# Layer input in two layouts: the norm's factors spread by a product of ones with a diagonal, in place of turning x on TensorE

## Chip, cores and metric

The kernel runs on one core of a Trainium2 chip. The metric is the device time of one execution in microseconds, the median of several. Names of engines: PE is TensorE, DVE is VectorE, ACT is ScalarE, POOL is GpSimd, SP is the engine whose queue issues most DMAs.

## What is computed

One layer of an encoder block on x of 1024 tokens by 1024 features, all in float32:

```python
h = rms_norm(x, norm_mix_g[l])                      # x * rsqrt(mean(x*x) + eps) * g
proj = jnp.einsum('bsd,de->bse', h, w_in[l])        # 28 tiles of 128 columns, and 8 gate columns
a_q, a_k, a_v, d_qkv, d_z, d_beta, d_alpha = jnp.split(proj, splits, axis=-1)
# group A: chunked band softmax attention; group B: gated DeltaNet with a causal convolution
mix = jnp.concatenate([a_out, d_out], axis=-1)
x = x + jnp.einsum('bse,ed->bsd', mix, w_out[l])
h = rms_norm(x, norm_ffn_g[l])
x = x + jnp.einsum('bsf,fd->bsd', jax.nn.silu(gate) * up, w_down[l])   # gate, up from h
```

This case is about the first two lines: the norm of x and the start of the projection.

## The kernel before

Every engine has a program of its own, written out by hand, and waits on semaphores. All large products are made in a split form: a float32 operand is a rounded part (hi) and the rest (lo), and hi times hi, hi times lo and lo times hi are summed in PSUM.

**Input stage.** x comes in eight tiles of 128 tokens (XIN, tokens on the partitions, issued by SP at line 697). For the projection it is needed with the features on the partitions. For token tile m the steps are:

1. ACT sums the squares (line 343) and takes the root (line 345), norm_stats, "stats".
2. DVE takes the reciprocal (line 356) and scales the row tile (line 360) into XN, two buffers, norm_scale, "scale".
3. PE turns it with 8 transposes of 128x128 into two banks of PSUM (line 377), norm_turn.
4. ACT copies the two banks as hi into HT (line 350), norm_hi, "hi".
5. DVE subtracts hi from the banks and writes lo into HT (line 368), norm_lo, "lo".

The orders of these steps on ACT and DVE are the lists INP_NORM_ACT and INP_NORM_DVE (lines 573 to 576). DVE goes scale 0, scale 1, lo 0, lo 1, scale 2, scale 3, lo 2, lo 3, and after tile 4 mixes the scale of tiles 6 and 7 with lo of tiles 4 and 5. DVE also fills the row EXT behind scale 1 (line 1781).

**PE in this stage** (lines 2346 to 2369). After 24 transposes of the identity, the turns of tiles 0 and 1 and 16 more transposes, it goes through four token quarters of 256 tokens. For each it makes the 8 gate columns (gate_columns, line 405, 16 products), then the turns of the next two token tiles, then tile 0 of the projection (columns_unit, line 392, 24 products). Both wait for lo of the quarter's second tile. After the fourth quarter, tiles 1 to 27 of the projection follow with all tokens at once, 48 products of 512 columns each, in project.

**Weights.** Each tile of weights ("unit", 512 KB) is loaded by SP (line 311) into one of two buffers, and POOL splits it in three steps (unit_split): the gain is multiplied in (line 319), hi is rounded (line 323), lo is subtracted (line 325). POOL does the gate columns first (gate_split), then unit 1, which is tile 0 of the projection, once XN of two tiles is written, and unit 2, which is tile 1, once XN of all eight is.

**SP's order** in the stage: x0, x1, unit 1, x2 to x7, nine small loads, and then unit 2 after the gate columns are split, and so on, each unit after the split of the one two before it.

Of the kernel before, what the change touches and what calls it, by code (L numbers as in the profile page):

```python
# [15 lines left out]
F32 = mybir.dt.float32  # L16
# [142 lines left out]
def hymba_block(nc, x, gate_cols, units, gain_mix, gain_q, gain_k, bias_rev, gain_att, conv_w, a_log, dt_bias,  # L159
                gain_dn, gain_ffn, w_gate, w_up, w_down, bias_ext, bias_rows, kept, hidden, down_t, gate_table, blocks, solved, solved_t, pre, out):  # L160
    with ExitStack() as ctx:
# [59 lines left out]
        with ExitStack() as stack:  # L221
# [52 lines left out]
        XN = PROJ[:, 17:19, :]  # L274
# [15 lines left out]
        small_in, gain_mix_in = sem("small_in"), sem("gain_mix_in")  # L290
        x_in = [sem(f"x_in{m}") for m in range(NT)]
        ext_in, ext_filled, ext_out = sem("ext_in"), sem("ext_filled"), sem("ext_out")
        bias_in = [sem(f"bias_in{pair}") for pair in range(NPAIR)]
# [4 lines left out]
        nrm = {w: {n: sem(f"norm_{w}_{n}") for n in  # L298
                   ("ssq", "root", "rstd", "xn", "turned", "hi", "lo")} for w in ("inp", "ffn")}
# [30 lines left out]
        def gate_split(pool):  # L330

            pool.wait_ge(gain_mix_in, 16)
# [20 lines left out]

        def norm_scale(dve, w, src, gain_bc, xn, m):
# [4 lines left out]
            if gain_bc is None:  # L359
                dve.tensor_scalar(xn[:, m % 2, :], src, rstd[:, m:m + 1], None, ALU.mult).then_inc(nrm[w]["xn"], 1)  # L360
            else:
                dve.scalar_tensor_tensor(out=xn[:, m % 2, :], in0=src, scalar=rstd[:, m:m + 1],
                                         in1=gain_bc, op0=ALU.mult, op1=ALU.mult).then_inc(nrm[w]["xn"], 1)
# [90 lines left out]
        ab_in = [sem(f"down_raw_in{i}") for i in range(RAWS)]  # L454
# [113 lines left out]
        def osum_bank(m):  # L568
# [7 lines left out]
        INP_NORM_DVE = [("scale", 0), ("scale", 1), ("lo", 0), ("lo", 1), ("scale", 2), ("scale", 3), ("lo", 2), ("lo", 3),  # L576
                        ("scale", 4), ("scale", 5), ("lo", 4), ("scale", 6), ("lo", 5), ("scale", 7), ("lo", 6), ("lo", 7)]
# [17 lines left out]
        with nc.Block() as block:  # L595
# [99 lines left out]
            def _(sp):  # L695
                for m in range(NT):
                    sp.dma_start(XIN[:, m, :], x[m * P:(m + 1) * P, :]).then_inc(x_in[m], 16)
                    if m == 1:
                        unit_dma(sp, 1, 1)
                for half in range(2):  # L700
                    sp.dma_start(gq_col[half * 64:(half + 1) * 64, :], gain_q).then_inc(small_in, 16)
                    sp.dma_start(gk_col[half * 64:(half + 1) * 64, :], gain_k).then_inc(small_in, 16)
# [5 lines left out]
                for j in range(2, U_OUT):  # L708
# [1837 lines left out]
```

## Time and profile before

| | us |
|---|---|
| median of 3 runs | 1279.91 |
| lowest and highest | 1278.64, 1280.67 |
| the profiled execution | 1279.22 |
| its span | 1277.3 |
| PE busy in the span | 1259.2 (99%) |
| POOL busy | 769.7 |
| DVE busy | 750.7 |
| ACT busy | 585.5 |

The span is the part of the execution between its first and its last instruction. In the rows below, times are microseconds from its start, and a line such as L360 is a line of the kernel. An entry with x24 is a run of 24 instructions of the same kind, shown by its start and its length. PE records of one product overlap, since products are pipelined. In square brackets stand the idle time of the engine before the entry and what ended it.

### The profile page before, as it was taken

To read this page: it belongs to the slowest core of one execution; us is meant where nothing else is said; L and a number is where in the kernel's file an instruction comes from. 1 tells how busy PE (TensorE), PEld (TensorE's weight loads), DVE (VectorE), ACT (ScalarE), POOL (GpSimd) and SP (SyncE) were. 2 spreads that over 40 slices of the span, in tenths; PEclk is the share of its full clock that TensorE was granted. 3 is DMA by queue.
4 is the path that set the end of the run, shared out by engine and by line. 5 is a ranking of instruction groups with operands and counts; after the bars stand their busy time and mean duration, and the time that the engine had idled before them with its cause. 6 is when DMAs were issued, how large, how long until landed. Compare 5 with 4: busy or idle time off the path is not lost.

```text
span 1277.3 us, 18239 instructions
## 1 busy us (share of the span) xinstructions
PE 1259.2 (99%) x6892; PEld 1056.4 (83%) x6892; DVE 750.7 (59%) x1031; ACT 585.5 (46%) x941; POOL 769.7 (60%) x523
## 2 busy tenths in 40 slices
PE   8999999999999999999999999999999999999998
PEld 7888888888887889888887888888888888888887
DVE  5565656846927767743687665565654566445452
ACT  6587645653137765652452333333333324544441
POOL 4354567764526563552258996889877875655541
DMA  5721355531135015532213355443244427985663
GB/s 185 252 63 35 92 148 143 138 108 50 35 64 176 3 45 185 182 136 109 73 51 115 155 208 190 178 161 142 117 161 190 189 110 268 315 296 182 202 194 147
DMA packets 83806, 184.86 MB, mean 145 GB/s; under 512 B 20920, under 2 KB 33280, under 8 KB 76680
## 3 DMA queue, kind: packets, MB, share of 16 engines
q1 hardware_dynamic: 78000, 179.96, 41.6%
q10 hardware_dynamic: 5720, 3.74, 1.0%
q8 instruction: 56, 0.92, 0.3%
q14 instruction: 30, 0.25, 0.1%
HBM read 129.31 MB, written 56.98 MB: 146 GB/s over the span
## 4 chain that ended last, share of the span: by engine, by line
PE 87%; DVE 5%; ACT 3%; issue 2%; POOL 2%; DMA 1%; ACTq 0%; DVEq 0%
PE ps L2301 29%; PE ps L392 23%; PE ps L2326 16%; PE ps L415 6%; PE ps L2104 2%; PE ps L2138 1%; PE ps L2126 1%; PE ps L2067 1%; PE ps L2084 1%; DVE SX L1864 1%; PE ps L377 1%; POOL WR L868 1%; PE ps L2207 1%; PE ps L2092 1%; ACT L1146 1%
## 5 line engine op out<-in xcount | busy, mean ns | idle before, releaser
L392 PE MATMUL ps<-HT,SPLIT 128*128 128x512 f32 (+1 forms) x1392 | 317.6, 385 | 0.0
L392 PEld LDWEIGHTS ps<-HT,SPLIT 128*128 128x128 f32 x1392 | 252.7, 188 | 49.3
L2326 PE MATMUL ps<-S,HI 128*128 128x512 f32 x616 | 189.8, 389 | 0.0
L1053 POOL TENSOR_TENSOR S<-RAB,S 128x512 fp32r<-128x512 f32 x77 | 107.6, 1401 | 90.7 <-ACT S L1226 90.4
L2326 PEld LDWEIGHTS ps<-S,HI 128*128 128x128 f32 x616 | 115.6, 188 | 24.1
L2301 PE MATMUL ps<-S,WR 128*128 128x512 f32 x516 | 120.5, 390 | 0.4 <-POOL WR L868 0.4
L2326 PE MATMUL ps<-S,LO 128*128 128x512 f32 x308 | 120.0, 389 | 0.0
L1742 DVE TENSOR_TENSOR LO<-RAB,HI 128x512 fp32r<-128x512 f32 x77 | 66.8, 878 | 90.3 <-ACT HI L1223 90.3
L2301 PE MATMUL ps<-HI,WR 128*128 128x512 f32 x360 | 115.1, 390 | 0.2 <-POOL WR L868 0.2
L2301 PEld LDWEIGHTS ps<-S,WR 128*128 128x128 f32 x516 | 96.8, 188 | 20.8 <-POOL WR L868 0.8
L2301 PE MATMUL ps<-HI,WX 128*128 128x512 f32 x344 | 112.8, 390 | 0.7 <-ACT UV L1191 0.7
L323 POOL CAST SPLIT<-RAW 128x1024 fp32r<-128x1024 f32 x30 | 32.4, 1080 | 109.0 <-PE ps L392 108.6
L1223 ACT ACTIVATE HI<-RAB 128x512 fp32r<-128x512 f32 x77 | 48.8, 633 | 105.1 <-PE ps L2326 64.6
L998 POOL TENSOR_TENSOR SX<-SX,row_inv 128x1280 f32<-128x1280 f32 (+4 forms) x32 | 57.9, 1813 | 50.6 <-DVE row_inv L1876 50.4
L2301 PEld LDWEIGHTS ps<-HI,WR 128*128 128x128 f32 x360 | 67.6, 188 | 14.6 <-POOL WR L868 0.6
L868 POOL TENSOR_TENSOR WX<-RAWU,WX 128x512 fp32r<-128x512 f32 x34 | 44.0, 1307 | 54.1 <-ACT WX L1181 54.1
L2301 PEld LDWEIGHTS ps<-HI,WX 128*128 128x128 f32 x344 | 64.6, 188 | 14.5 <-issue 1.1
L325 POOL TENSOR_TENSOR SPLIT<-RAW,SPLIT 128x1024 fp32r<-128x1024 f32 x30 | 73.5, 2449 | 2.4
L2301 PE MATMUL ps<-LO,WR 128*128 128x512 f32 x180 | 70.1, 390 | 0.0
L319 POOL TENSOR_TENSOR RAW<-RAW,gain_mix_col 128x1024 f32<-128x1024 f32 x28 | 56.3, 2010 | 22.6 <-DVE PROJ L360 12.1
L2326 PEld LDWEIGHTS ps<-S,LO 128*128 128x128 f32 x308 | 57.8, 188 | 11.9
L2301 PE MATMUL ps<-LO,WX 128*128 128x512 f32 x172 | 67.0, 389 | 0.0
(289 smaller groups left out, 2553.8 us busy)
## 6 DMA issues: line engine op xcount, KB each, us to landing
hidden<-HB SPq DMA_DIRECT2D x11, 1792.0 KB, 6.6
RAB<-hidden SPq DMA_DIRECT2D x77, 256.0 KB, 3.1
RAW<-units SPq DMA_DIRECT2D x36, 512.0 KB, 4.0
RAWG<-w_gate SPq DMA_DIRECT2D x11, 1024.0 KB, 10.8
RAWU<-w_up SPq DMA_DIRECT2D x11, 1024.0 KB, 4.9
RAWD<-w_down SPq DMA_DIRECT2D x11, 1024.0 KB, 8.8
down_t<-RAWD SPq DMA_DIRECT2D x11, 1024.0 KB, 3.9
RAB<-down_t SPq DMA_DIRECT2D x44, 256.0 KB, 3.5
```

Of the source, the lines that this page charges most:

```text
L319: pool.tensor_tensor(blocks_of, blocks_of, gain_mix_col[:, :].unsqueeze(2).to_broadcast([P, KT, P]), ALU.mult).then_inc(hi_done, 1)
L323: pool.tensor_copy(dst[:, 0, :], RAW[:, slot, :]).then_inc(hi_done, 1)
L325: pool.tensor_tensor(dst[:, 1, :], RAW[:, slot, :], dst[:, 0, :].bitcast(F32), ALU.subtract).then_inc(split_done, 1)
L392: mm = pe.matmul(ps[:, bank + a // HALF, a % HALF:a % HALF + width], w, right[other][:, k, a:a + width], start=(k == order[0] and part == ...
L415: mm = pe.matmul(ps[:, bank + dh, :], left(part), unit[:, other, dh * HALF:(dh + 1) * HALF], start=(first and part == 0 and other == 0), s ...
L868: pool.tensor_tensor(weights(n)[:, 1, :], weight_whole(p, u, i), weights(n)[:, 0, :].bitcast(F32), ALU.subtract).then_inc(F["lo"], 1)
L998: pool.tensor_tensor(both, both, row_inv[:, i:i + 2].unsqueeze(2).to_broadcast([P, 2, n]), ALU.mult).then_inc(A["scaled"], 2)
L1053: pool.tensor_tensor(down_b(q, 1), RAB[:, q % RAWS, 1, :], down_b(q, 0).bitcast(F32), ALU.subtract).then_inc(R["b_lo"], 1)
L1223: act.activation(down_a(q, 0), RAB[:, q % RAWS, 0, :], ACT.Copy).then_inc(R["hi"], 1)
L1742: dve.tensor_tensor(down_a(q, 1), RAB[:, q % RAWS, 0, :], down_a(q, 0).bitcast(F32), ALU.subtract).then_inc(R["a_lo"], 1)
L2301: mm = pe.matmul(ps[:, bank, :], weights(n)[:, part, k * P:(k + 1) * P], left_block(i, other, k), start=(i in (1, 5, 6, 7 if p else 4) and ...
L2326: mm = pe.matmul(ps[:, bank + t, :], down_a(q, part)[:, t * P:(t + 1) * P], down_b(q, other), start=(p == 0 and i in (1, 6, 5, 7) and part ...
```

## The change

x is given to the kernel a second time, arranged by the host as x_t: for each tile of 128 tokens the features lie on the partitions. Per token tile, the steps are now:

- SP loads both layouts, in the order x0, x1, xT0, xT1, unit 1, x2, x3, xT2, xT3, unit 2 (after the split of the gate columns), x4, x5, xT4, xT5, x6, x7, xT6, xT7.
- ACT sums the squares and takes the root from the row tile, as before.
- DVE takes the reciprocal and multiplies the identity by it, a diagonal of 128 columns (inp_diag, "diag").
- PE multiplies a square of ones with the diagonal: every partition then holds the factors of the 128 tokens as a row (inp_spread).
- DVE multiplies the turned tile, in SBUF, by that row, from PSUM, for all eight blocks of features (inp_scale, "scale").
- ACT copies it as hi (inp_hi), and DVE subtracts (inp_lo), now from SBUF.

The turns of the input on PE and XN are gone. The orders of ACT and of the quarters are the same. POOL's waits for XN are waits for two diagonals and for all eight scalings. The filling of EXT moves behind diagonal 7.

```diff
--- before
+++ after
@@ -271,7 +271,8 @@
         gate_raw = RAW[:, 0, 0:KT * NGATE].rearrange("p (k c) -> p k c", c=NGATE)
-        XN = PROJ[:, 17:19, :]
+        XT = PROJ[:, 1:1 + NT, :].rearrange("p m (k c) -> p m k c", c=P)
+        RDIAG = PROJ[:, 17:19, 0:P]
         JUNK = PROJ[:, 16, :]
@@ -287,16 +288,16 @@
 
-        small_in, gain_mix_in = sem("small_in"), sem("gain_mix_in")
+        small_in, gain_mix_in = sem("small_in"), sem("gain_mix_and_ext_in")
         x_in = [sem(f"x_in{m}") for m in range(NT)]
-        ext_in, ext_filled, ext_out = sem("ext_in"), sem("ext_filled"), sem("ext_out")
-        bias_in = [sem(f"bias_in{pair}") for pair in range(NPAIR)]
+        ext_filled, ext_out = sem("ext_filled"), sem("ext_out")
+        bias_in = [sem(f"xt_then_bias_in{pair}") for pair in range(NPAIR)]
         out_stored = sem("out_stored")
...
         hi_done, split_done, unit_used = sem("hi_done"), sem("split_done"), sem("unit_used")
-        nrm = {w: {n: sem(f"norm_{w}_{n}") for n in
-                   ("ssq", "root", "rstd", "xn", "turned", "hi", "lo")} for w in ("inp", "ffn")}
+        nrm = {"inp": {n: sem(f"norm_inp_{n}") for n in ("ssq", "root", "rstd", "diag", "spread", "scaled", "hi", "lo")},
+               "ffn": {n: sem(f"norm_ffn_{n}") for n in ("ssq", "root", "rstd", "xn", "turned", "hi", "lo")}}
         conv_first, conv_tap = sem("conv_first"), sem("conv_tap")
@@ -329,7 +330,7 @@
 
-            pool.wait_ge(gain_mix_in, 16)
+            pool.wait_ge(gain_mix_in, 32)
             pool.wait_ge(raw_in[0], 16)
@@ -351,16 +352,47 @@
 
+        def inp_diag(dve, m):
+
+            dve.wait_ge(nrm["inp"]["root"], m + 1)
+            dve.reciprocal(rstd[:, m:m + 1], ssq[:, m:m + 1]).then_inc(nrm["inp"]["rstd"], 1)
+            dve.wait_ge(nrm["inp"]["rstd"], m + 1)
+            ge(dve, nrm["inp"]["spread"], m - 1)
+            dve.tensor_scalar(RDIAG[:, m % 2, :], ident[:, :], rstd[:, m:m + 1], None, ALU.mult).then_inc(nrm["inp"]["diag"], 1)
+
+        def inp_spread(pe, m):
+
+            pe.wait_ge(nrm["inp"]["diag"], m + 1)
+            ge(pe, nrm["inp"]["scaled"], m - 1)
+            pe.matmul(ps[:, m % 2, 0:P], ones[:, :], RDIAG[:, m % 2, :],
+                      start=True, stop=True).then_inc(nrm["inp"]["spread"], 1)
+
+        def inp_scale(dve, m):
+
+            dve.wait_ge(xt_in[m], 16)
+            dve.wait_ge(nrm["inp"]["spread"], m + 1)
+            dve.tensor_tensor(XT[:, m, :, :], XT[:, m, :, :],
+                              ps[:, m % 2, 0:P].unsqueeze(1).to_broadcast([P, KT, P]),
+                              ALU.mult).then_inc(nrm["inp"]["scaled"], 1)
+
+        def inp_hi(act, m):
+
+            act.wait_ge(nrm["inp"]["scaled"], m + 1)
+            act.activation(HT[:, 0, :, tokens(m)], XT[:, m, :, :], ACT.Copy).then_inc(nrm["inp"]["hi"], 1)
+
+        def inp_lo(dve, m):
+
+            dve.wait_ge(nrm["inp"]["hi"], m + 1)
+            dve.tensor_tensor(HT[:, 1, :, tokens(m)], XT[:, m, :, :], HT[:, 0, :, tokens(m)].bitcast(F32),
+                              ALU.subtract).then_inc(nrm["inp"]["lo"], 1)
+
         def norm_scale(dve, w, src, gain_bc, xn, m):
...
             ge(dve, nrm[w]["turned"], m - 1)
-            if gain_bc is None:
-                dve.tensor_scalar(xn[:, m % 2, :], src, rstd[:, m:m + 1], None, ALU.mult).then_inc(nrm[w]["xn"], 1)
-            else:
-                dve.scalar_tensor_tensor(out=xn[:, m % 2, :], in0=src, scalar=rstd[:, m:m + 1],
-                                         in1=gain_bc, op0=ALU.mult, op1=ALU.mult).then_inc(nrm[w]["xn"], 1)
+            dve.scalar_tensor_tensor(out=xn[:, m % 2, :], in0=src, scalar=rstd[:, m:m + 1],
+                                     in1=gain_bc, op0=ALU.mult, op1=ALU.mult).then_inc(nrm[w]["xn"], 1)
 
@@ -451,7 +483,8 @@
         R = {n: sem("down_" + n) for n in ("hi", "a_lo", "b_lo", "block", "done", "copied", "x", "x_in")}
-        ab_in = [sem(f"down_raw_in{i}") for i in range(RAWS)]
+        ab_in = [sem(f"xt_then_down_raw_in{i}") for i in range(RAWS)]
+        xt_in = bias_in + ab_in
 
@@ -573,8 +606,13 @@
                         ("stats", 4), ("stats", 5), ("hi", 4), ("stats", 6), ("hi", 5), ("stats", 7), ("hi", 6), ("hi", 7)]
-        INP_NORM_DVE = [("scale", 0), ("scale", 1), ("lo", 0), ("lo", 1), ("scale", 2), ("scale", 3), ("lo", 2), ("lo", 3),
-                        ("scale", 4), ("scale", 5), ("lo", 4), ("scale", 6), ("lo", 5), ("scale", 7), ("lo", 6), ("lo", 7)]
+        INP_NORM_DVE = [("diag", 0), ("diag", 1), ("scale", 0), ("scale", 1), ("lo", 0), ("lo", 1),
+                        ("diag", 2), ("diag", 3), ("scale", 2), ("scale", 3), ("lo", 2), ("lo", 3),
+                        ("diag", 4), ("diag", 5), ("scale", 4), ("scale", 5), ("lo", 4), ("diag", 6), ("lo", 5), ("diag", 7),
+                        ("scale", 6), ("scale", 7), ("lo", 6), ("lo", 7)]
+        FIRST_UNITS = [("gates", 0), ("spread", 1), ("tile_0", 0), ("gates", 1), ("spread", 2), ("tile_0", 1),
+                       ("gates", 2), ("spread", 3), ("tile_0", 2), ("gates", 3), ("tile_0", 3)]
+        GATE_BANK = 4
         FFN_NORM_ACT = [("stats", 0), ("stats", 1), ("stats", 2), ("stats", 3), ("cast", 0), ("part", 0), ("part", 1),
@@ -693,10 +731,16 @@
             def _(sp):
-                for m in range(NT):
-                    sp.dma_start(XIN[:, m, :], x[m * P:(m + 1) * P, :]).then_inc(x_in[m], 16)
-                    if m == 1:
+                for pair in range(NT // 2):
+                    for m in (2 * pair, 2 * pair + 1):
+                        sp.dma_start(XIN[:, m, :], x[m * P:(m + 1) * P, :]).then_inc(x_in[m], 16)
+                    for m in (2 * pair, 2 * pair + 1):
+                        sp.dma_start(XT[:, m, :, :], x_t[m].rearrange("p (k c) -> p k c", c=P)).then_inc(xt_in[m], 16)
+                    if pair == 0:
                         unit_dma(sp, 1, 1)
+                    if pair == 1:
+                        sp.wait_ge(split_done, 1)
+                        unit_dma(sp, 2, 0)
                 for half in range(2):
@@ -705,7 +749,7 @@
                 sp.dma_start(dtb_row[:, :], dt_bias.partition_broadcast(P)).then_inc(small_in, 16)
-                for j in range(2, U_OUT):
+                for j in range(3, U_OUT):
                     sp.wait_ge(split_done, j - 1)
@@ -965,7 +1009,7 @@
                 gate_split(pool)
-                pool.wait_ge(nrm["inp"]["xn"], 2)
+                pool.wait_ge(nrm["inp"]["diag"], 2)
                 unit_split(pool, 1, 1, 0, 2)
@@ -986,7 +1030,7 @@
                     if j == 2:
-                        pool.wait_ge(nrm["inp"]["xn"], NT)
+                        pool.wait_ge(nrm["inp"]["scaled"], NT)
                     unit_split(pool, j % 2, j // 2 + 1, j - 1 if j > 2 else 0, j + 1)
@@ -1219,7 +1263,7 @@
                     act.wait_ge(F["prod"], PLACE[NPF - 1, UP, (1 if q < 4 else 5)] + 1)
-                act.wait_ge(ab_in[q % RAWS], 32 * (q // RAWS + 1))
+                act.wait_ge(ab_in[q % RAWS], 16 + 32 * (q // RAWS + 1))
                 act.activation(down_a(q, 0), RAB[:, q % RAWS, 0, :], ACT.Copy).then_inc(R["hi"], 1)
@@ -1243,7 +1287,7 @@
                 act.dma_start(RAW[:, 0, 0:KT * NGATE], gate_cols).then_inc(raw_in[0], 16)
-                act.dma_start(EXT[0:NHA, 4 * P - 1:4 * P + 2 * CLIP], bias_rev).then_inc(ext_in, 16)
+                act.dma_start(EXT[0:NHA, 4 * P - 1:4 * P + 2 * CLIP], bias_rev).then_inc(gain_mix_in, 16)
                 act.wait_ge(consts, 1)
@@ -1251,7 +1295,7 @@
                     else:
-                        norm_hi(act, "inp", m, (HT[:, 0, :, :], HT[:, 1, :, :]), 0)
+                        inp_hi(act, m)
 
@@ -1774,14 +1818,16 @@
                 for step, m in INP_NORM_DVE:
-                    if step == "scale":
-                        norm_scale(dve, "inp", XIN[:, m, :], None, XN, m)
-                        if m == 1:
-                            dve.wait_ge(ext_in, 16)
+                    if step == "diag":
+                        inp_diag(dve, m)
+                        if m == 7:
+                            dve.wait_ge(gain_mix_in, 32)
                             dve.tensor_copy(EXT[0:NHA, 0:4 * P - 1],
                                             EXT[0:NHA, 4 * P - 1:4 * P].to_broadcast([NHA, 4 * P - 1])).then_inc(ext_filled, 1)
+                    elif step == "scale":
+                        inp_scale(dve, m)
                     else:
-                        norm_lo(dve, "inp", m, (HT[:, 0, :, :], HT[:, 1, :, :]), 0)
+                        inp_lo(dve, m)
                 dve.wait_ge(small_in, 9 * 16)
@@ -1852,7 +1898,7 @@
                     two = bias_of(pair)
-                    dve.wait_ge(bias_in[pair], 16)
+                    dve.wait_ge(bias_in[pair], 32)
                     dve.memset(two[CHUNK:P, :, 0:CHUNK], NEG).then_inc(A["masked"], 1)
@@ -2350,24 +2396,25 @@
                 for m in range(2):
-                    norm_turn(pe, "inp", XN, m, 0)
+                    inp_spread(pe, m)
                 for i in range(WARM_NEXT):
                     pe.transpose(ps[:, 7, 0:P], ident[:, :], ident[:, :])
-                for quarter in range(4):
+                for what, quarter in FIRST_UNITS:
                     span = (quarter * 2 * P, (quarter + 1) * 2 * P)
-                    for slot in range(2):
-                        pe.wait_ge(nrm["inp"]["lo"], 2 * quarter + 2)
-                        pe.wait_ge(split_done, slot + 1)
-                        if slot == 0:
-                            mm = gate_columns(pe, 4, HTP, *span)
-                        else:
-                            mm = columns_unit(pe, slot, 4 + 2 * slot, HTP, *span)
-                        if quarter == 3:
-                            mm.then_inc(unit_used, 1)
-                        if quarter < 3 and slot == 0:
-                            for m in (2 * quarter + 2, 2 * quarter + 3):
-                                norm_turn(pe, "inp", XN, m, 0)
-
+                    if what == "spread":
+                        for m in (2 * quarter, 2 * quarter + 1):
+                            inp_spread(pe, m)
+                        continue
+                    pe.wait_ge(nrm["inp"]["lo"], 2 * quarter + 2)
+                    if what == "gates":
+                        pe.wait_ge(split_done, U_GATES + 1)
+                        mm = gate_columns(pe, GATE_BANK, HTP, *span)
+                    else:
+                        t = 0 if what == "tile_0" else 1
+                        pe.wait_ge(split_done, U_TILE + t + 1)
+                        mm = columns_unit(pe, slot_of(t), 4 + 2 * slot_of(t), HTP, *span)
+                    if quarter == 3:
+                        mm.then_inc(unit_used, 1)
 
@@ -2488,6 +2535,10 @@
 
+def _feature_tiles(x):
+    return np.ascontiguousarray(x.reshape(NT, P, KT, P).transpose(0, 3, 2, 1)).reshape(NT, P, KT * P)
+
+
 def _gate_columns(w_in):
@@ -2509,6 +2560,7 @@
         "x": np.ascontiguousarray(x[0]),
+        "x_t": _feature_tiles(np.asarray(x[0])),
         "gate_cols": _gate_columns(np.asarray(w_in[0])),
```

## Rows read from the trace of the kernel before

**Rows 1.** the page: the span, and the chain's shares by engine
```profile
span 1277.3 us, 18239 instructions
...
PE 87%; DVE 5%; ACT 3%; issue 2%; POOL 2%; DMA 1%; ACTq 0%; DVEq 0%
```

**Rows 2.** waits of PE before 62 us: line, releaser: total us, times, longest
```profile
PE ps L405 <- DVE HT L368: 1.5, 2, 0.9
PE ps L377 <- DVE PROJ L360: 0.9, 2, 0.7
```

**Rows 3.** the chain before 80 us: start us, us, engine, tile, line, instructions
```profile
26.92 2.04 PE ps L405 x16
28.96 1.75 PE ps L377 x16
30.70 2.87 PE ps L392 x24
33.58 1.82 PE ps L405 x16
35.40 4.26 PE ps L392 x30
```

**Rows 4.** timeline of ACT: start us, us, engine, line, out<-in, shape, [idle before]
```profile
4.65 1.06 ACT L343 ACTIVATE PROJ<-PROJ 128x1024 f32<-128x1024 f32 x1 [0.81 <-DMA PROJ<-x]
...
9.68 1.03 ACT L350 ACTIVATE HT<-ps 128x1024 fp32r<-128x1024 f32 x1 [0.28 <-PE ps L377]
10.60 1.05 ACT L343 ACTIVATE PROJ<-PROJ 128x1024 f32<-128x1024 f32 x1
...
11.78 0.29 ACT L345 ACTIVATE ssq<-ssq,eps_col 128x1 f32<-128x1 f32 x1
11.98 1.04 ACT L343 ACTIVATE PROJ<-PROJ 128x1024 f32<-128x1024 f32 x1
```

**Rows 5.** timeline of DVE in the input stage
```profile
7.54 0.16 DVE L356 RECIPROCAL rstd<-ssq 128x1 f32<-128x1 f32 x1 [0.36 <-ACT ssq L345]
...
8.41 0.41 DVE L1781 COPY PROJ<-PROJ 8x511 f32<-8x511 f32 x1
9.43 2.53 DVE L368 TENSOR_TENSOR HT<-ps,HT 128x1024 fp32r<-128x1024 f32 x2 [0.61 <-ACT HT L350]
...
12.30 2.39 DVE L360 TENSOR_SCALAR PROJ<-PROJ,rstd 128x1024 f32<-128x1024 f32 x1
...
14.80 0.75 DVE L360 TENSOR_SCALAR PROJ<-PROJ,rstd 128x1024 f32<-128x1024 f32 x1
...
30.93 2.35 DVE L368 TENSOR_TENSOR HT<-ps,HT 128x1024 fp32r<-128x1024 f32 x2 [2.98 <-ACT HT L350]
```

**Rows 6.** timeline of POOL in the input stage
```profile
8.58 2.00 POOL L319 TENSOR_TENSOR RAW<-RAW,gain_mix_col 128x1024 f32<-128x1024 f32 x1 [0.90 <-DVE PROJ L360]
10.64 1.04 POOL L323 CAST SPLIT<-RAW 128x1024 fp32r<-128x1024 f32 x1
11.76 2.38 POOL L325 TENSOR_TENSOR SPLIT<-RAW,SPLIT 128x1024 fp32r<-128x1024 f32 x1
```

**Rows 7.** busy time in a stretch: us, busy by engine, PEclk, DMA share, GB/s
```profile
4.00:14.00 10.00, 9.15 (x69) 8.02 (x67) 6.55 (x9) 7.51 (x14) 6.47 (x6) 1.00 1.03 411
```

**Rows 8.** DVE L1449 by source (ns min/median/max), then timelines of DVE and POOL
```profile
L1449 DVE TENSOR_TENSOR SQS<-PROJ,SQS x8: 1224/1224/1227, 46.3 to 134.4; 128x1024 fp32r<-128x1024 f32 x8
...
70.04 2.46 DVE L1454 SCALAR_TENSOR_TENSOR PROJ<-PROJ 128x1024 f32<-128x1024 f32 x1 [0.89 <-ACT PROJ L1063]
...
69.02 2.41 POOL L325 TENSOR_TENSOR SPLIT<-RAW,SPLIT 128x1024 fp32r<-128x1024 f32 x1
...
71.38 2.89 POOL L319 TENSOR_TENSOR RAW<-RAW,gain_mix_col 128x1024 f32<-128x1024 f32 x1
```

**Rows 9.** first transposes in the timeline; L2379 by source (ns min/median/max)
```profile
2.90 4.46 PE L2350 MATMUL ps<-ident 128*128 128x128 f32 x24 [2.90 <-POOL ident L953]
...
L2379 PE MATMUL ps<-gstep,tri x2: 189/232/274, 77.2 to 77.2; 128*128 128x32 f32 x2
```

More of the change, by code:

```diff
@@ L156, in ge, with hymba_block @@
     eng.wait_ge(sem, value)
-def hymba_block(nc, x, gate_cols, units, gain_mix, gain_q, gain_k, bias_rev, gain_att, conv_w, a_log, dt_bias,
+def hymba_block(nc, x, x_t, gate_cols, units, gain_mix, gain_q, gain_k, bias_rev, gain_att, conv_w, a_log, dt_bias,
                 gain_dn, gain_ffn, w_gate, w_up, w_down, bias_ext, bias_rows, kept, hidden, down_t, gate_table, blocks, solved, solved_t, pre, out):
```

## The prediction

> **What bounds the kernel now.** I read the page first: PE holds 87% of the chain that ended last, of a span of 1277.3 us [rows 1]. Behind the input stage there is hardly a gap to win back, so what counts is the moment at which PE is through with tile 0 of the last token quarter and goes on to tile 1 without a break. The changed steps all lie before that moment, and I take every later microsecond as moving with it. Next the waits of PE in the first 62 us: 2.4 us in four waits for DVE, beside the one for the first constants [rows 2]. Then the chain: from 26.92 us it stays on PE, gate columns of quarter 2 (2.04 us), 16 turns of x (1.75), tile 0 of quarter 2 (2.87), gate columns of quarter 3 (1.82), and tile 0 of quarter 3 from 35.40, whose 24 products of 2.87 us end at **38.27 us** [rows 3]. So the last stretch is bound by PE's own queue, and there the turns, 0.11 us each, are real time: turns of tiles 2 to 7 are 48 of these, 5.3 us. Before 26.92 the chain goes back and forth between ACT, DVE and PE. Last I read the stage on ACT, DVE and POOL, since the question is whether they can feed PE sooner once the turns are gone.
>
> **What the change takes away.** 64 turns on PE (48 between the first gate columns and the end of tile 0), eight scalings of 0.75 us on DVE [rows 5], and PSUM as source of hi and lo.
>
> **What it adds, and the price of each.**
> - Eight transfers of 512 KB. The queues move 411 GB/s while they are full [rows 7], so one takes 524288 B / 411 = 1.27 us. The first tile of x is there at 4.65 [rows 4]; in the new order x1 lands at 5.9, xT0 at 7.2, xT1 at 8.4, the weights of tile 0 at 9.7 (as third they were there before POOL began at 8.58 [rows 6]), x2 at 11.0, x3 at 12.2, and, one unit of weights among them, x6, x7 at 22 to 24 and xT7 at 26. SP now waits for the split of the gate columns before it issues the weights of tile 1 and all tiles from x4 on. That split ends before 8.58 [rows 6]; by then nine transfers are queued, 4.7 MB, which last to about 14 us. POOL's gate split waits for one more load of 8 KB, issued right behind the gate columns; it has until 9.7. Cost nothing; without this cover, the later tiles would come late by the length of the wait.
> - A reciprocal (0.16 [rows 5]) and a diagonal of 128 columns on DVE, for each tile. No row has that scaling; between the reciprocal's 0.16 and the 0.41 of a 511-column copy [rows 5] I take 0.25 with its gap, 0.45 for both.
> - One product of ones with the diagonal: a product of fp32 with 32 columns ran as 2 records of 0.19 to 0.27 us [rows 9]; with 128 columns I take 0.35 from the diagonal to a result that can be read, 0.3 to 0.5.
> - A scaling of the turned tile from SBUF and PSUM. Its like is lo today: 2 in 2.53 us with a gap, 2.35 in another place [rows 5]: 1.22 each, against 0.75 for the scaling that goes. Half a microsecond more, 8 times.
> - hi from SBUF: 1.03 from PSUM [rows 4], 1.05 for a square of SBUF data: no change.
> - lo from two SBUF operands. Alone such an operation takes 1.22 [rows 8], no change. **Beside POOL it is not alone**: the operation at 70.04 with both operands in PROJ took 2.46 instead, and ended about one duration after POOL's split at 69.02 did; POOL's next one, from 71.38, took 2.89 instead of 2.00 [rows 6, 8]. The two take turns, whole instructions at a time. Today's lo, with an operand in PSUM, ran in 2.53 for two in the middle of POOL's work from 8.58 to 14.14 [rows 5, 6]; the scaling of SBUF data at 12.30 took 2.39 instead of 0.75. So lo and the diagonals lose time to POOL's splits, and the new scaling does not.
> - The copy of 511 columns (0.41) moves from behind scale 1, where DVE then waits anyhow, to a place between diagonal 7 and scale 6, on the chain: 0.4 us.
> - **A queue order on PE**: the spread of quarter q+1 stands behind the gate columns of quarter q, and those wait for lo of that quarter. So scale of the next pair can't start before lo + 2.0 (gate columns) + 0.35. Before, turns stood there too, but only hi behind them.
>
> The rule that I read from these rows stands also in the Trainium skill, SBUF — State Buffer, section "SBUF: two separate sides": the port pair of DVE and GpSimd is locked for a whole instruction, by a DVE operation with two SBUF inputs too. It speaks against this change; by it the sum is the 7.7 below, without it 2.6.
>
> **The sum, step by step** (a pair of statistics on ACT: 1.38 from one to the next, root 1.47 behind its start [rows 4]).
> Quarter 0: diagonal 1 from 7.54 [rows 5] to 8.0; scale 0 to 9.2, scale 1 to 10.45; hi to 11.55. POOL starts tile 0's weights when they land: 9.7 to 11.7 (2.00), cast 1.04, lo 2.38 [rows 6]. lo 0 is queued at 10.45, gets its turn at 11.7, ends 12.9; POOL casts to 14.0; lo 1 ends at 15.2 (today 11.96, the end of rows 5's pair at 9.43). POOL's last step runs from 15.2 to 17.6, and the diagonal of tile 2 must let it pass: 17.85. Spread 18.2, scale 2 and 3 to 20.75.
> Quarter 1: hi 3 21.8, lo 3 23.25; statistics 4 and 5 follow hi 3, root 24.7; gate columns 23.3 to 25.35, spread 25.7, scale 4 and 5 to 28.2.
> Quarter 2: statistics 6 stand between hi 4 and hi 5, so hi 5 ends 30.5, lo 5 31.8; statistics 7, diagonal 7 and the copy 32.8, but gate columns last till 33.9 and the spread till 34.25; scale 6 and 7 to 36.75.
> Quarter 3: lo 6 to 38.0; POOL, which waits for scale 7 to begin tile 1's weights, is next, to 39.9; lo 7 to 41.15. Gate columns 1.9 and tile 0 2.87: **46.0 us against 38.27, 7.7 us later**. PE, freed of the turns, stands idle instead. Tile 1's split is done at 44.6 (39.9, lo 7, then 1.04 and 2.38), still under this cover. SP's later loads and zero stores hang on that split and move with it; I cost that at nothing, and if it came out otherwise PE would wait for weights a few tiles on.
> The profiled execution took 1279.22 us, 0.69 below the median 1279.91; 7.7 on both gives 1286.9 and 1287.6. I predict for the median: **1287.6**. If POOL does not come in between lo 6 and lo 7 it is 5.8 (1285.7); if it comes ahead of both, 8.8 (1288.7).
>
> **Rivals.**
> (B) Chain without port losses. lo from two SBUF tiles runs in 1.22 throughout: lo 1 12.95, scale 3 17.75, scale 5 25.05, scale 7 33.5, lo 7 36.0, end 40.9: 2.6 later, 1282.5. For it: DVE might be done before POOL starts if the weights come late. Against it: rows 8.
> (C) Clock. The first 24 transposes took 4.46 us (0.18 each), 16 turns later 1.75 (0.11) [rows 3, 9], so PE starts slower; granted clock in the windows is 1.00 all the same [rows 7]. Now PE would stand idle 4.8 us ahead of the first gate columns and some 3 and 4 us ahead of those of quarters 2 and 3. At half pace the first gate columns cost 2 us more, of which 1.3 reach scale 2, and the last gate columns and tile 0 up to 4.9. With the sum: 1289 to 1294, say 1291. Against it: the gaps are short and the wide products between them fill PE. The Trainium skill, TensorE: Matmul & The Clock Gate, section "HAM oscillation — how this bites in real kernels", says that an idle PE falls to 1.2 GHz and each stretch behind such a gap starts cold.
> (D) The other side: faster. DVE and ACT keep up, and PE is the bound from quarter 0 on: from lo 1 at 12.95 four times 1.9 + 2.87 and three pairs of spreads of 0.4: 33.2, 5.1 us earlier, 1274.8. It decides once lo 7 ends before 33.5. The transfers don't forbid it (xT7 at 26), but statistics, diagonal, spread, scale, hi and lo would have to overlap across quarters, which the orders on DVE and ACT don't let them.
> (E) It doesn't do what it says: the stage is as long as it was, as what PE loses in waits it had in turns; 1280 within 2.5.
>
> **How the numbers follow.** Forecast with port and chain 0.60; B 0.12; C 0.10; D 0.09; E 0.09. A measurement of this kernel can tell about 0.2%, 2.6 us, from no change. B lies at that edge, and I put half of it on either side. Faster 0.09; same 0.09 + 0.06 = 0.15; slower 0.76. Range: D and E (0.18) are left out below, so it begins under B, at 1281.8; above it takes in the forecast's dearest order and most of C: 1291.8.
>
> **What would show it.** Forecast: lo 1 near 15, lo 3 near 23, lo 5 near 32, lo 7 near 41, PE waiting on DVE's lo and scale for some 8 us in all; lo 0 and lo 1 and the diagonal of tile 2 longer than 2 us where POOL works, and 1.22 in quarters 1 and 2. B: lo 1.22 everywhere. C: gate columns of 16 in 3.5 us or more. D: PE without a gap from lo 1 on. The prediction is wrong if lo 7 ends before 36, or if some slack behind 46 us takes the delay back.

## The result, and the profile after

The changed kernel takes **1288.72 us** (median of 6 runs, 1285.7 to 1291.0) against 1279.59 for the kernel before; the ratio is **1.0073, 95% interval 1.0058 to 1.0088**. By the ratio it is slower by 9.3 us, by the medians 9.1. The forecast was 1287.6, with a range of 1281.8 to 1291.8.

From the page of the changed kernel: its span, PE's busy time and clock in 40 slices of 32 us, and the chain's shares.

```profile
span 1286.2 us, 18167 instructions
...
PE 1259.3 (98%) x6844; PEld 1055.5 (82%) x6844; DVE 758.0 (59%) x1039; ACT 585.9 (46%) x941; POOL 772.2 (60%) x523
...
PEclk9899999999999999999999999999999999999999
...
PE 85%; DVE 8%; issue 2%; ACT 2%; POOL 2%; DMA 1%; DVEq 0%; SPq 0%; ACTq 0%; POOLq 0%
```

The span is 8.9 us longer than before [rows 1]. DVE holds 8% of the chain instead of 5%. PE has 48 instructions fewer, yet is as busy as before; the second slice, where PEclk reads 8, points to the reason, and the windows in the section on the transposes bear it out: some of its products ran at a lower clock.

Waits of PE before 62 us in the changed kernel, which answer to [rows 2]:

```profile
PE ps L437 <- DVE HT L386: 11.8, 4, 4.2
```

Four waits for lo, one ahead of the gate columns of each quarter, 11.8 us in place of 2.4. The timeline of PE, with ACT's first step of the convolution (which starts as tile 0 of the projection ends, at 38.31 us in the kernel before and 48.05 here):

```profile
14.84 3.20 PE L437 MATMUL ps<-HT,gate_parts 128*16 128x256 f32 x16 [4.18 <-DVE HT L386]
...
23.34 2.03 PE L437 MATMUL ps<-HT,gate_parts 128*16 128x256 f32 x16 [1.57 <-DVE HT L386]
...
31.64 2.96 PE L437 MATMUL ps<-HT,gate_parts 128*16 128x256 f32 x16 [2.96 <-DVE HT L386]
...
34.40 1.05 PE L367 MATMUL ps<-PROJ 128*128 128x128 f32 x4
...
41.60 2.73 PE L437 MATMUL ps<-HT,gate_parts 128*16 128x256 f32 x16 [3.06 <-DVE HT L386]
...
44.12 5.28 PE L424 MATMUL ps<-HT,SPLIT 128*128 128x256 f32 x30
...
48.05 1.12 ACT L1122 ACTIVATE PROJ<-ps,taps 128x1024 f32<-128x1024 f32 x1 [2.62 <-PE ps L424]
```

The same step of ACT in the kernel before:

```profile
38.31 1.12 ACT L1078 ACTIVATE PROJ<-ps,taps 128x1024 f32<-128x1024 f32 x1 [1.80 <-PE ps L392]
```

The same 16 products take 2.03 us in quarter 1, and 3.20, 2.96 and 2.73 in the quarters with gaps of 4.18, 2.96 and 3.06 us ahead of them. DVE in this stage (L386 is lo, L361 a diagonal, L374 the new scaling), and POOL beside it:

```profile
8.81 2.35 DVE L374 TENSOR_TENSOR PROJ<-PROJ,ps 128x1024 f32<-128x1024 f32 x2 [0.99 <-PE ps L367]
...
9.83 1.90 POOL L320 TENSOR_TENSOR RAW<-RAW,gain_mix_col 128x1024 f32<-128x1024 f32 x1 [2.55 <-DMA RAW<-units]
...
11.15 3.63 DVE L386 TENSOR_TENSOR HT<-PROJ,HT 128x1024 fp32r<-128x1024 f32 x2
11.79 1.91 POOL L324 CAST SPLIT<-RAW 128x1024 fp32r<-128x1024 f32 x1
...
13.79 3.23 POOL L326 TENSOR_TENSOR SPLIT<-RAW,SPLIT 128x1024 fp32r<-128x1024 f32 x1
...
14.89 2.20 DVE L361 TENSOR_SCALAR PROJ<-ident,rstd 128x128 f32<-128x128 f32 x1
...
20.92 2.36 DVE L386 TENSOR_TENSOR HT<-PROJ,HT 128x1024 fp32r<-128x1024 f32 x2
...
35.13 2.35 DVE L374 TENSOR_TENSOR PROJ<-PROJ,ps 128x1024 f32<-128x1024 f32 x2 [2.60 <-PE ps L367]
...
37.48 4.06 DVE L386 TENSOR_TENSOR HT<-PROJ,HT 128x1024 fp32r<-128x1024 f32 x2
37.57 2.89 POOL L320 TENSOR_TENSOR RAW<-RAW,gain_mix_col 128x1024 f32<-128x1024 f32 x1 [18.77 <-DVE PROJ L374]
```

Two lo take 2.36 us where POOL is idle (20.92) and 3.63 and 4.06 where it splits weights; POOL's cast takes 1.91 instead of 1.04 [rows 6]. A diagonal of 128 columns, 0.29 us of work, takes 2.20 behind POOL's step. The scaling, with its operand in PSUM, takes 2.35 for two in both places, beside POOL's step at 9.83 and with POOL idle at 35.13. And scale 6 starts at 35.13, after 2.60 us of waiting for the spread, which stood behind the gate columns on PE.

### The profile page after: what moved, and what is told of

Read it like the earlier page. It is cut to its first block, busy times and chain, and to the rows that moved or that the text cites. A ratio compares the mean times of both kernels' runs of the same rounds, so it can differ in the third digit from the quotient of the medians.

```text
span 1286.2 us, 18167 instructions
## 1 busy us (share of the span) xinstructions
PE 1259.3 (98%) x6844; PEld 1055.5 (82%) x6844; DVE 758.0 (59%) x1039; ACT 585.9 (46%) x941; POOL 772.2 (60%) x523
## 4 chain that ended last, share of the span: by engine, by line
PE 85%; DVE 8%; issue 2%; ACT 2%; POOL 2%; DMA 1%; DVEq 0%; SPq 0%; ACTq 0%; POOLq 0%
PE ps L2347 26%; PE ps L424 23%; PE ps L2372 15%; PE ps L447 7%; PE ps L2150 2%; PE ps L2184 1%; PE ps L2172 1%; PE ps L2130 1%; PE ps L2113 1%; DVE SX L1910 1%; DVE HT L386 1%; PE ps L437 1%; DMA RAWD<-w_down 1%; POOL WR L912 1%; PE ps L2138 1%
## 5 line engine op out<-in xcount | busy, mean ns | idle before, releaser
L2347 PEld LDWEIGHTS ps<-HI,WX 128*128 128x128 f32 x344 | 64.6, 188 | 15.2 <-issue 1.0
L1518 DVE SCALAR_TENSOR_TENSOR PROJ<-ps,taps,PROJ 128x1023 f32<-128x1023 f32 (+2 forms) x36 | 46.1, 1282 | 36.1 <-ACT PROJ L1122 35.3
```

The costliest lines, as they stand in the source:

```text
L1518: dve.scalar_tensor_tensor(out=y, in0=bank_pair(slot_of(t), 4).rearrange("p b c -> p (b c)")[:, 0:T - d], scalar=taps[:, t, CONV - 1 - d:C ...
L2347: mm = pe.matmul(ps[:, bank, :], weights(n)[:, part, k * P:(k + 1) * P], left_block(i, other, k), start=(i in (1, 5, 6, 7 if p else 4) and ...
```

## The experiments

Three theories, each with its place: the **port** (DVE's lo and diagonals take turns with POOL), PE's **queue order** (the spread stands behind the gate columns) and the **clock** (PE cools in its new gaps: products behind them run at a lower granted clock; such products are called cold below, the others warm). Rivals: the 4 MB more to load (**data**), and that the ping-pong of ACT and DVE, which hand each tile to one another as scale, hi and lo, is all there is. "End" below is the start of ACT's first convolution step in the trace of each kernel. Of two profiled executions of the changed kernel one has it at 48.05 and one at 45.86, so single ends carry up to 2 us of chance. (That second comparison was expected at 1.007 and an end of 48 give or take 1; the ratio came so, the end did not.) Each ratio is known to 0.001 to 0.0015 either way, so the difference of two of the single edits is known to about 0.002, or 2.6 us: the edits' gains below are clear of zero, their sizes are not sharp.

| kernel | ratio to before, 95% interval | end, us |
|---|---|---|
| before | 1 | 38.31 |
| changed | 1.0073 (1.0058 to 1.0088) | 48.05 |
| changed, again | 1.0069 (1.0055 to 1.0083) | 45.86 |
| spread ahead of gate columns | 1.0047 (1.0032 to 1.0062) | 45.15 |
| scaled tile in PSUM | 1.0045 (1.0030 to 1.0060) | 45.20 |
| transposes in PE's gaps | 1.0041 (1.0026 to 1.0056) | 45.09 |
| POOL's split on one block | 1.0023 (1.0012 to 1.0034) | 43.71 |
| before, with the new loads | 1.0006 (0.9997 to 1.0015) | 39.58 |
| three edits | 1.0049 (1.0037 to 1.0062) | 44.24 |
| three edits, diagonals from PSUM | 1.0040 (1.0027 to 1.0053) | 44.50 |
| new queue order | 1.0015 (1.0006 to 1.0023) | 39.77 |
| new queue order, diagonals from PSUM | 1.0007 (0.9998 to 1.0015) | 40.90 |

The prediction took every microsecond lost before the end of tile 0 as lost for the whole kernel. The traces bear that out: in all eleven that follow before's, the delay of the span agrees with the delay of this end within 1.5 us (8.9 and 9.7 for the changed kernel, 1.0 and 1.5 for the new queue order).

### Queue order

```diff
-        FIRST_UNITS = [("gates", 0), ("spread", 1), ("tile_0", 0), ("gates", 1), ("spread", 2), ("tile_0", 1),
-                       ("gates", 2), ("spread", 3), ("tile_0", 2), ("gates", 3), ("tile_0", 3)]
+        FIRST_UNITS = [("gates", 0), ("spread", 1), ("tile_0", 0), ("spread", 2), ("gates", 1), ("tile_0", 1),
+                       ("spread", 3), ("gates", 2), ("tile_0", 2), ("gates", 3), ("tile_0", 3)]
```

> The changed kernel, with the spread of the next pair ahead of the gate columns in PE's queue for quarters 1 and 2 (the order was: gate columns, spread). Queue-order theory: in the changed kernel scale 6 starts at 35.13 us though diagonal 7 and the copy are done at 32.5, since the spread stands behind 2.96 us of gate columns; here it starts at about 32.6 and the end of tile 0 comes 2.5 us earlier, 45.5 instead of 48.0; quarter 1 gains nothing, as diagonal 5 is not done before 25.3 there. Median about 1286.2. Rival (the ping-pong of ACT and DVE is the bound, not PE's queue): less than 0.5 us.

PE and DVE at the place in question:

```profile
33.25 0.61 PE L367 MATMUL ps<-PROJ 128*128 128x128 f32 x4
33.62 2.16 PE L437 MATMUL ps<-HT,gate_parts 128*16 128x256 f32 x16
33.75 2.35 DVE L374 TENSOR_TENSOR PROJ<-PROJ,ps 128x1024 f32<-128x1024 f32 x2 [0.40 <-PE ps L367]
```

Scale 6 waits 0.40 us for the spread instead of 2.60, and starts at 33.75 instead of 35.13, though in this execution diagonal 0 came 0.9 us later than in the changed kernel's. The ratio falls by 0.0026, 3.3 us, where 2.5 were expected; with intervals of 0.0015 either way the two agree, and the rival's half microsecond is barely excluded by the ratio alone. The trace decides for the queue: the wait for the spread is gone. The edit also changed PE's gaps, and this trace has gate columns of 3.60 and 3.38 us in quarters 0 and 1 but 2.16 and 2.03 in quarters 2 and 3, so part of the gain may be the clock's.

### The scaled tile in PSUM

```diff
+        def spread_of(m):
+            return ps[:, 4 + m // 4, (m % 4) * P:(m % 4 + 1) * P]
+
+        def scaled_of(m):
+            return bank_pair(m % 2).rearrange("p b (k c) -> p (b k) c", c=P)
...
-            dve.tensor_tensor(XT[:, m, :, :], XT[:, m, :, :],
-                              ps[:, m % 2, 0:P].unsqueeze(1).to_broadcast([P, KT, P]),
+            dve.tensor_tensor(scaled_of(m), XT[:, m, :, :],
+                              spread_of(m).unsqueeze(1).to_broadcast([P, KT, P]),
```

(hi and lo read scaled_of(m) too. Scale of either tile waits for both spreads of the pair and for lo of the tile two before it, and the spread waits for no scaling.)

> The changed kernel, but the scaled turned tile goes to two banks of PSUM, and hi and lo read it there as in the kernel before; the rows of factors go to the banks of the gate columns. Port theory: lo has an operand in PSUM, so it runs in 1.2 us beside POOL in quarters 0 and 3 (3.63 for two and 4.06 for two in the changed kernel), POOL's cast and lo of tile 0 are not held up (1.91 and 3.23 become 1.04 and 2.4), the diagonal of tile 2 comes 1.6 us earlier and lo 7 another 1.7: 3.3 us earlier in all, median about 1285.4; if PSUM as destination costs more than 1.22 for a scaling, less. Clock theory alone: no change, as the gaps of PE stay. Data theory (the extra 4 MB): no change.

DVE's lo in quarters 0 and 3, and POOL's cast beside the first:

```profile
11.62 2.36 DVE L392 TENSOR_TENSOR HT<-ps,HT 128x1024 fp32r<-128x1024 f32 x2
12.62 1.04 POOL L324 CAST SPLIT<-RAW 128x1024 fp32r<-128x1024 f32 x1
...
14.32 1.90 DVE L361 TENSOR_SCALAR PROJ<-ident,rstd 128x128 f32<-128x128 f32 x1
...
36.35 2.35 DVE L392 TENSOR_TENSOR HT<-ps,HT 128x1024 fp32r<-128x1024 f32 x2
```

The port theory holds: lo 2.36 and 2.35 for two beside POOL, the cast 1.04, and only the diagonal, from SBUF, still waits (1.90). The ratio falls by 0.0028, 3.6 us for 3.3 expected. The clock did not stay out of this trace either: its gate columns took 2.69 in quarter 1 and 2.45 in quarter 3, behind gaps of only 1.96 us.

### Transposes in PE's gaps

```diff
+WARM_BANK = (7, 2, 2, 2)
...
+                    if what == "gates":
+                        for i in range((36, 10, 24, 24)[quarter]):
+                            pe.transpose(ps[:, WARM_BANK[quarter], 0:P], ident[:, :], ident[:, :])
```

> The changed kernel, with transposes of the identity put in PE's queue ahead of the gate columns of quarters 0 to 3 (36, 10, 24, 24 of them, 0.11 us each), where PE had stood idle for 4.2, 1.6, 3.0 and 3.1 us. Clock theory: the granted clock is 1.00 throughout, the gate columns take 2.0 us in every quarter (3.20, 2.96 and 2.73 in quarters 0, 2 and 3 of the changed kernel), and the end of tile 0 comes 0.9 + 1.1 + 1.7 = 3.7 us earlier, 44.3 instead of 48.0; median about 1285.0. Port theory alone: these products are slow for another reason, and nothing changes; the fillers could even delay the gate columns by a few tenths.

All gate columns of this kernel:

```profile
15.36 2.03 PE L438 MATMUL ps<-HT,gate_parts 128*16 128x256 f32 x16 [0.82 <-DVE HT L387]
...
23.05 2.00 PE L438 MATMUL ps<-HT,gate_parts 128*16 128x256 f32 x16 [0.51 <-DVE HT L387]
...
31.32 2.03 PE L438 MATMUL ps<-HT,gate_parts 128*16 128x256 f32 x16 [0.31 <-DVE HT L387]
...
40.15 2.03 PE L438 MATMUL ps<-HT,gate_parts 128*16 128x256 f32 x16 [0.86 <-DVE HT L387]
```

2.0 us everywhere, as the clock theory wants, with no change to the operands or to DVE. Windows of the changed kernel show the other side (PE busy, PEld, DVE, ACT, POOL, then the granted clock, DMA share and GB/s):

```profile
15.00:20.00 5.00, 5.00 (x31) 4.15 (x30) 3.88 (x5) 0.17 (x1) 3.48 (x7) 0.66 1.03 410
20.00:25.00 5.00, 3.43 (x30) 2.92 (x30) 3.92 (x7) 4.62 (x8) 0.00 (x0) 1.00 1.03 407
...
30.00:35.00 5.00, 3.36 (x19) 2.63 (x20) 2.00 (x4) 1.66 (x4) 0.00 (x0) 0.74 0.00 0
...
40.00:45.00 5.00, 3.40 (x21) 2.78 (x22) 2.66 (x3) 0.57 (x1) 4.86 (x4) 0.77 0.45 168
```

1.00 is the level of 2.4 GHz; 0.66, 0.74 and 0.77 are stretches partly at 1.2 GHz, each behind a gap of PE. The ratio falls by 0.0032, 4.1 us give or take 2.7; 3.7 were expected. The section that the prediction named for this rival (the Trainium skill, TensorE: Matmul & The Clock Gate, section "HAM oscillation — how this bites in real kernels") has stretches behind an idle gap start cold, and these rows agree: 0.66, 0.74 and 0.77.

The end fell less in the traces: 45.09 is only 0.8 us before the changed kernel's second trace. There the clock had cost little:

```profile
40.91 2.04 PE L437 MATMUL ps<-HT,gate_parts 128*16 128x256 f32 x16 [2.57 <-DVE HT L386]
```

### POOL's split on one block

```diff
+            if j in (2, 3):
+                n = P
...
+                part = RAW[:, slot, 0:n]
```

(These are the weights of tiles 0 and 1: each of the three steps works on 128 of 1024 columns.)

> The changed kernel, but POOL's three steps for the weights of tiles 0 and 1 of the projection work on one block of 128 columns instead of 1024, and PE uses that block for all eight: the two tiles are not the reference's. POOL then has next to nothing to do while DVE works on lo 0, lo 1, the diagonal of tile 2, lo 6 and lo 7. Port theory: these take 1.22 and 0.29 us, lo 1 ends at 13.5 instead of 14.8, lo 7 about 4 us earlier than 41.5, the end of tile 0 at about 44; median 1284.5 to 1285.5, the same gain as with the scaled tile in PSUM or a little more. Rival (DVE's own work is slow from SBUF, whatever POOL does): lo stays at 1.8 to 2.0 us and nothing changes.

```profile
10.37 0.40 POOL L319 TENSOR_TENSOR RAW<-RAW,gain_mix_col 128x128 f32<-128x128 f32 x1 [2.71 <-DMA RAW<-units]
...
10.62 2.46 DVE L396 TENSOR_TENSOR HT<-PROJ,HT 128x1024 fp32r<-128x1024 f32 x2
...
13.31 0.44 DVE L371 TENSOR_SCALAR PROJ<-ident,rstd 128x128 f32<-128x128 f32 x1
...
36.16 2.56 DVE L396 TENSOR_TENSOR HT<-PROJ,HT 128x1024 fp32r<-128x1024 f32 x2
```

Here lo is as in the changed kernel, both operands in SBUF, and only POOL's share is smaller: 2.46 and 2.56 for two, the diagonal 0.44. So it is POOL that costs DVE the time, not SBUF as such. The ratio falls by 0.0050, 6.4 us, more than the 3.2 to 4.2 expected. Since the diagonal of tile 2 is free too, it beats the variant with PSUM; the rest of the surplus I can't place, and two of its gate columns were still cold in the trace (3.33 and 3.22 us in quarters 0 and 2). The profiled execution was the longest of this kernel's eight, 1285.53 us against a median of 1284.07, so its end of 43.71 may be late by a microsecond or so.

### The loads alone

```diff
+                        sp.dma_start(XT[:, m, :], x_t[m]).then_inc(xt_in[m], 16)
```

(In the kernel before, with SP's loads in the changed kernel's order. No engine computes on what they bring.)

> The kernel before, with the eight loads of the turned x added in the order of the changed kernel, and nothing that reads them (ACT waits for them ahead of its first convolution step). It measures the transfers alone. Data theory: x2 comes at 11.0 us instead of 8.4, tile 0's weights at 9.7 to 10.7, x4 at 17.3 to 18; POOL's split is done 1.2 to 2 us later, and the end of tile 0 comes 3 us or more later. My reckoning: 0.5 to 1.5 us later (38.8 to 39.8), as the statistics start at 10.60, 17.70 and 23.23 in the kernel before, when these tiles are there or nearly; time within 0.15% of before.

```profile
10.42 1.90 POOL L320 TENSOR_TENSOR RAW<-RAW,gain_mix_col 128x1024 f32<-128x1024 f32 x1 [2.79 <-DMA RAW<-units]
...
11.59 1.06 ACT L344 ACTIVATE PROJ<-PROJ 128x1024 f32<-128x1024 f32 x1 [0.42 <-DMA PROJ<-x]
...
39.58 1.12 ACT L1086 ACTIVATE PROJ<-ps,taps 128x1024 f32<-128x1024 f32 x1 [1.78 <-PE ps L393]
```

Weights 1.84 us later on POOL than at 8.58 [rows 6], 0.42 us of waiting for x2, and the end 1.3 us later: the ratio is 1.0006 with 1 in its interval. The data theory is out as the main cause; a microsecond may be its share.

### Together

The three edits and the copy of 511 columns back behind diagonal 1, with the spread kept in the last block of the tile's own two banks, and 24, 10, 10 and 20 fillers (the transposes) ahead of the four gate columns. In this kernel and the next, the fillers ahead of the last gate columns overwrite those of quarter 2.

> The three edits at once on the changed kernel (scaled tile in PSUM, spread of the next pair ahead of the gate columns, transposes of the identity in PE's gaps) and the copy of 511 columns back behind diagonal 1. If the three terms (port, queue order, clock) are the whole of the delay, it is gone: the end of tile 0 falls from 48.0 us to between 38.5 and 40, and the time is that of the kernel before within 0.15%, 1280 to 1282. If the single gains of 2.9, 2.9 and 3.0 us overlap (each edit also shortens the gaps that cool the clock), it stays at 41 to 43 us, 1283 to 1285. Under the data theory (4 MB more to load) it stays above 42 us whatever is done on the engines.

```profile
28.00 3.04 PE L431 MATMUL ps<-HT,SPLIT 128*128 128x256 f32 x24
...
30.88 0.61 PE L374 MATMUL ps<-PROJ 128*128 128x128 f32 x4
...
37.15 2.35 PE L2413 MATMUL ps<-ident 128*128 128x128 f32 x20
...
39.25 2.07 PE L444 MATMUL ps<-HT,gate_parts 128*16 128x256 f32 x16
```

The gains did not add: 1.0049, no better than any one of the edits, and the end of 44.24 lies outside all that was expected but the data theory's "above 42", which the new queue order below rules out with the same loads. DVE was quick now (lo 7 done at 36.05), and **PE's queue became the bound**. The spread of tiles 6 and 7 stood behind tile 0 of quarter 1, which was late since the spread of tiles 4 and 5 had been put ahead of its gate columns and a filler too. Lo 3 was done at 21.05, but the gate columns of quarter 1 started at 25.67, and of the fillers ahead of them 10 took 2.34 us, twice the 0.11 us each of warm ones. Ahead of the last gate columns 20 fillers took 2.35 us at a moment at which PE no longer had a gap.

With two more edits on top (diagonals of tiles 2 and 3 from the identity in PSUM, statistics of tile 6 ahead of hi 4):

> The version with the three edits, and two more: the diagonals of tiles 2 and 3 are made from the identity that the warm-up left in PSUM, so that POOL's split can't hold them up (2.20 us for the first of them in the changed kernel), and the statistics of tile 6 stand ahead of hi 4 on ACT. Port theory: diagonal 2 takes 0.3 us beside POOL, scale 2 starts 1.5 us earlier, and lo 5 another 0.7; the end of tile 0 at 37 to 38.5 us, 1 to 1.5 us earlier than with the three edits alone; time 1279.5 to 1281, the same as before. If the ping-pong of ACT and DVE had slack, no gain.

```profile
13.33 2.39 POOL L327 TENSOR_TENSOR SPLIT<-RAW,SPLIT 128x1024 fp32r<-128x1024 f32 x1
13.46 0.35 DVE L362 TENSOR_SCALAR PROJ<-ps,rstd 128x128 f32<-128x128 f32 x1
```

Diagonal 2 took 0.35 us beside POOL and scale 2 started at 15.51, as the port theory has it. The end did not move: 44.50, where 37 to 38.5 was expected. PE's queue held it: scale 6 waited 3.14 us for its spread, behind gate columns of quarter 1 that took 3.61 us, and tile 0.

So the queue was put together from that trace:

```diff
+        FIRST_UNITS = [("warm", 24), ("gates", 0), ("spread", 1), ("tile_0", 0), ("gates", 1), ("spread", 2), ("tile_0", 1),
+                       ("warm", 16), ("spread", 3), ("gates", 2), ("tile_0", 2), ("gates", 3), ("tile_0", 3)]
```

> Scaled tile in PSUM and the copy behind diagonal 1, as in the combined version, but PE's queue is put together anew from what that one's trace shows (spread 6 stood behind tile 0 of quarter 1 until 30.9 us; the last fillers pushed gate columns 3 to 39.25 us though lo 7 was done at 36.05): spread of tiles 4 and 5 behind the gate columns again, spread of tiles 6 and 7 ahead of them, fillers only ahead of gate columns 0 (24) and of the last spread (16). Queue theory: scale 6 starts at 29.4, gate columns 3 at 34.5 behind tile 0 of quarter 2, the end of tile 0 at 39 to 40 us against 44.2 in the combined version; time 1280 to 1281.5, the kernel before within 0.2%. If what is left is the ping-pong of ACT and DVE, the end stays above 42 us.

```profile
29.70 2.35 DVE L380 TENSOR_TENSOR ps<-PROJ,ps 128x1024 f32<-128x1024 f32 x2
...
34.88 1.98 PE L443 MATMUL ps<-HT,gate_parts 128*16 128x256 f32 x16
...
39.77 1.12 ACT L1128 ACTIVATE PROJ<-ps,taps 128x1024 f32<-128x1024 f32 x1 [1.80 <-PE ps L430]
```

Scale 6 at 29.70, the end at 39.77, 1.5 us after before's; ratio 1.0015. The loss is down from 9.3 us to 1.9. The granted clock from 12 to 40 us was 1.00. The run holds all the treatments at once, the copy of 511 columns behind diagonal 1 among them, which no run moved alone: its 0.4 us stays as reckoned.

> The version with the new order of PE's queue, and the diagonals of tiles 2 and 3 made from the identity in PSUM, and the statistics of tile 6 ahead of hi 4. From the traces so far scale 2 starts 0.85 us earlier and the root of tile 7 another 0.7: the end of tile 0 at 38 to 39 us, 38.3 in the kernel before. Time 1279 to 1281: no measurable difference from before, and so nothing left of the loss; a clear gain on the kernel before (over 0.2%) would need the end at 35.5 us or earlier, which neither theory gives.

```profile
23.76 1.06 ACT L344 ACTIVATE PROJ<-PROJ 128x1024 f32<-128x1024 f32 x1 [2.39 <-DMA PROJ<-x]
...
29.72 3.57 PE L443 MATMUL ps<-HT,gate_parts 128*16 128x256 f32 x16
...
40.90 1.12 ACT L1128 ACTIVATE PROJ<-ps,taps 128x1024 f32<-128x1024 f32 x1 [1.80 <-PE ps L430]
```

1.0007, no measurable difference from before. The profiled execution shows what is left: the statistics of tile 6, moved forward, waited 2.39 us for x6 (here the data theory bites), and one set of gate columns was cold in spite of the fillers, 3.57 us. The expected end of 38 to 39 was missed. The cold gate columns are 1.5 us of it (3.57 against 2.08 in the run before); what the wait for x6 cost is less clear, as scale 6 started at 29.23, still ahead of the 29.70 of the run before. No version beats the kernel before.

## Why the prediction was right, and what it had by luck

Its steps against the trace of the changed kernel (us):

| step | predicted | measured |
|---|---|---|
| lo 1 ends | 15.2 | 14.8 |
| diagonal 2 ends | 17.85 | 17.1 |
| scale 3 ends | 20.75 | 20.9 |
| lo 3 ends | 23.25 | 23.3 |
| scale 5 ends | 28.2 | 28.1 |
| lo 5 ends | 31.8 | 31.6 |
| gate columns 2 end | 33.9 | 34.6 |
| scale 7 ends | 36.75 | 37.5 |
| lo 7 ends | 41.15 | 41.5 |
| tile 0 ends | 46.0 | 48.05 |

- **The port.** The lengthened lo and POOL's turn between lo 6 and lo 7 came as worked out, and two runs (the scaled tile in PSUM, POOL with little to do) show the cause from either side. Rival B, the chain without port losses, was priced at 2.6; POOL with little to do measured 1.0023, 2.9 us, though not as a clean case of B, as it had cold gate columns and the later data too. The diagonal was a worse place than its 0.3 us suggest.
- **The queue order.** Right in place and size: 1.4 us in the trace for scale 6 though the start was 0.9 late, 3.3 by the ratio, some of it perhaps the clock's.
- **The clock.** Here the prediction erred. It stood as a rival with 0.10, and the forecast had no term for it; in fact it comes on top of the port and the chain. The argument against it, that the products between the gaps fill PE, didn't hold. Against the trace with PE kept busy, the way from the start of gate columns 0 to scale 2 took 0.8 us more in the first trace of the changed kernel and 0.5 in the second, that from gate columns 2 to scale 6 1.1 and 0.65, that from gate columns 3 to the end 1.5 (6.45 us from 41.60 to 48.05 against 4.94) and nothing: 3.4 and 1.2 us in all. Rival C's own sign, gate columns of 3.5 us or more, would have missed this, as the longest took 3.20. With PE kept busy the kernel is at 1.0041, **5.2 us**, and its end at 45.09, 6.8 later than before. So the 7.7 of the sum was 1 to 2.5 us too dear for what it counted, and the clock, about 4 us by the ratios with 2.7 either way, made up for it and more: 9.3. That the total came within 1.6 us of the forecast is in part luck, two errors against each other. The right account is the forecast and rival C at once, which had been priced at 1289 to 1294, just above the 1288.72 measured.
- **Where the sum was too dear.** In the handovers between DVE and POOL: lo 1 was 0.4 us and diagonal 2 0.75 us earlier than reckoned, each turn taking a few tenths less. The later steps agree in the table because cold gate columns gave it back: in the trace with PE kept busy, scale 6 starts at 33.68 and lo 7 ends at 40.1, against the 34.3 and 41.15 of the sum, though POOL began on the weights at 10.34 there and not at 9.7.
- **The data.** Costed at nothing but for the later weights, it is 1.3 us in the trace of the loads alone, and 0.8 by a ratio that can't be told from 1.
- **Rivals D and E** are out: PE did lose its turns, and waited 11.8 us instead of 2.4. (The forecast's sign said some 8 us; its own gaps, 4.8 and some 3 and 4, come to 12. Another sign, lo 0 and lo 1 longer than 2 us, was loose too: the pair took 3.63.)

## What to carry to other kernels

Work taken off the busiest engine is a gain only if what feeds it can come sooner; work the chain of the feeding engines through in their own orders before counting the saving. When a step's source moves from PSUM to SBUF, look at what POOL does in that moment, and when a busy PE gets gaps, count the clock as a further term of the sum and not as an alternative to it. Single edits that each give back 3 us need not add: the next bound, here PE's in-order queue with its fillers, takes over.

## What the runs showed of the hardware

- A diagonal of 128 x 128 waited for a whole step of POOL, 2.20 us for 0.29 us of work, and with its source in PSUM it took 0.35 beside the same step.
- The clock's cost is not the same from one execution to the next: the last gate columns of the changed kernel took 2.73 us in one and 2.04 in the other, with gaps of 3.06 and 2.57 us ahead of them, and the spans differ by 2.3 us (1286.2 and 1283.9).
- The length of the gap alone does not tell: with the scaled tile in PSUM, the gate columns of quarter 1 took 2.69 us behind a gap of 1.96, and those of quarter 2 2.01 behind one of 2.60.

```profile
21.98 2.69 PE L443 MATMUL ps<-HT,gate_parts 128*16 128x256 f32 x16 [1.96 <-DVE HT L392]
```

- Transposes some microseconds ahead do not always guard against it: with 16 of them ahead of the last spread the gate columns of quarter 2 took 2.08 us in one version, and 3.57 in the other.
